# Slot sums of a two-tile transformer kernel shared between VectorE and TensorE, with gates by halves and routing spread

### Which function is being tuned?

```python
def peer(xn, wq, subkeys, u, v):
    q = (xt @ wq).reshape(T, 8, 2, 128)
    s1 = jnp.einsum('thd,nd->thn', q[:, :, 0], subkeys[0])
    s2 = jnp.einsum('thd,nd->thn', q[:, :, 1], subkeys[1])
    v1, i1 = lax.top_k(s1, 16)
    v2, i2 = lax.top_k(s2, 16)
    cand = (v1[..., :, None] + v2[..., None, :]).reshape(T, 8, 256)
    sc, ci = lax.top_k(cand, 16)
    idx = e1 * 128 + e2                      # e1, e2: the keys behind the 16 best
    gate = jax.nn.softmax(sc, axis=-1)
    def chunk(args):                         # 128 tokens at a time
        h = jax.nn.gelu(jnp.einsum('cd,chkd->chk', xc, u[ic]))
        return jnp.einsum('chk,chkd->cd', gc * h, v[ic])
...
h = h + peer(rmsnorm(h, ffn_norm), ...)
return rmsnorm(h, final_norm)
```

### What does the change do?

TensorE adds 16 of the first tile's slots (odd slots from 96 on) and 40 of the second tile's (every third below 120) in PSUM: ScalarE writes the identity, scaled by a slot's gates, into one of 16 places of `act32`, four matmuls multiply it with the row's four quarters, and VectorE adds the four PSUM banks to the residual at the end. Exponentials, GELU and gates are made for half the heads at a time. The first tile's second routing half moves from the second tile's first panel to its qkv panels 1 to 4, three steps to a unit; 24 steps of the second tile's first half go into the last four units of its last panel. In the second tile's wo, in and out panels more slots of the first tile are run. One landing place is lent to the weights from wo on only. The first tile's last norm is made while the second tile's slots run.

```diff
-                         ROUTE_LANDING: (first[1, ("qkv", 2)], first[1, ("kv",)]),
+                         ROUTE_LANDING: (first[1, ("wo", 0)], first[1, ("kv",)]),
...
-                slot_steps[name, u] = (u % 2) if name != ("qkv", 0) or u > 2 else 0
+                if name[0] in ("in", "out"):
+                    slot_steps[name, u] = int(u % 2 or u == 4)
+                elif name[0] == "wo":
+                    slot_steps[name, u] = 1
+                else:
+                    slot_steps[name, u] = (u % 2) if name != ("qkv", 0) or u > 2 else 0
...
+        PE_TILES = [[j for j in range(SLOTS) if (j % 3 == 1 and j < 120 if t else j % 2 and j >= 96)] for t in range(TT)]
+        diag = [act32[:, k, :] for k in range(DK)]
+        PE_BANKS = [(0, 1, 2, 3), (4, 5, 6, 7)]
...  # tensor, after the second tile's last scores
+            for t in range(TT):
+                for j in PE_TILES[t]:
+                    n = row_no(t, 1, j)
+                    q.wait_ge(*diag_made.at((t, j)))
+                    q.wait_ge(row_in[n % NROWS], 16 * (n // NROWS + 1))
+                    for b, bank in enumerate(PE_BANKS[t]):
+                        if j == PE_TILES[t][0]:
+                            wait_free(bank)
+                        mm = e.matmul(ps[bank][:, :], diag[diag_no(t, j) % DK], rows[n % NROWS][:, b * BANK:(b + 1) * BANK],
+                                      start=j == PE_TILES[t][0], stop=j == PE_TILES[t][-1], **nochk)
+                    mm.then_inc(*pe_added.tick((t, j)))
...  # scalar
+            def slot_weights(t, half):
+                cols = slice(half * HS, (half + 1) * HS)
+                q.wait_ge(*dotted.at((t, (half + 1) * HS - 1)))
+                q.wait_ge(*route_cut.at((t, half)))
+                e.activation(route[:, t, cols], route[:, t, cols], ACT.Exp).then_inc(*route_exp.tick((t, half)))
+                e.activation(hidden[:, t, cols], hidden[:, t, cols], ACT.Gelu_apprx_tanh).then_inc(
+                    *gelu_made.tick((t, half)))
+            def diagonals(t):
+                q.wait_ge(*used(1, ("wq", 1)))
+                for j in PE_TILES[t]:
...
+                    q.wait_ge(*gated.at((t, j // HS)))
+                    e.activation(diag[k % DK], ident, ACT.Copy, scale=route[:, t, j:j + 1]).then_inc(
+                        *diag_made.tick((t, j)))
...
+            diagonals(0)
+            slot_weights(1, 0)
+            out_square(0)
+            slot_weights(1, 1)
+            diagonals(1)
+            out_square(1)
...  # vector
+            def add_banks(t):
+                q.wait_ge(*pe_added.at((t, PE_TILES[t][-1])))
+                q.wait_ge(*added_row.at(added[t]))
+                for b, bank in enumerate(PE_BANKS[t]):
+                    at = resid[:, t, b * BANK:(b + 1) * BANK]
+                    e.tensor_tensor(at, ps[bank][:, :], at, ALU.add).then_inc(*added_row.tick(("banks", t, b)))
...
             def slots(t):
-                yield from slot_dots(t)
-                slot_gates(t)
-                yield from slot_sums(t)
+                for j, _ in enumerate(slot_dots(t)):
+                    if j == HS + 8:
+                        slot_gates(t, 0)
+                    yield
+                for j, _ in enumerate(slot_sums(t)):
+                    if j == 6:
+                        slot_gates(t, 1)
+                    yield
...  # first panel of the second tile
-                        route_steps(80 if u == 0 else 12)
+                        if u == 0:
+                            route_steps(0, SLOTS)
...  # heads(p), qkv panels 1 to 4
+                        if t:
+                            route_steps(1, 3)
...  # last panel, wq 1
+                    if t and u >= 4:
+                        for _ in range(6):
+                            next(last_routing[0], None)
...
-            for i, _ in enumerate(route_half(1, 0)):
+            for i, _ in enumerate(last_routing[0]):
                 if i % 4 == 3:
                     slot_tiles(1)
             for _ in first_slots:
                 pass
-            last_slots, last_route = slots(1), route_half(1, 1)
-            for _ in last_slots:
-                for _ in range(4):
-                    next(last_route, None)
...
+            for i, _ in enumerate(slots(1)):
+                for _ in range(4):
+                    next(last_routing[1], None)
+                if i == 24:
+                    add_banks(0)
+                if i == 96:
+                    final(0)
+                if i == SLOTS + SLOTS - len(PE_TILES[1]) - 5:
+                    add_banks(1)
+            final(1)
...  # gpsimd: what lets a row buffer go
+                elif before % SLOTS in PE_TILES[before // (2 * SLOTS)]:
+                    q.wait_ge(*pe_added.at((before // (2 * SLOTS), before % SLOTS)))
```

More of the change, by code:

```diff
@@ L404, in build @@
         chosen, route_cut, route_exp = signal("chosen"), signal("route_cut"), signal("route_exp")
+        gated, diag_made, pe_added = signal("gated"), signal("diag_made"), signal("pe_added")
         dotted, gelu_made, added_row = signal("dotted"), signal("gelu_made"), signal("added_row")
@@ L482, in build, with diag_no, row_no @@
         made = np.cumsum(list(slot_steps.values()))
-        ALL_DOTTED = list(slot_steps)[int(np.argmax(made >= SLOTS))]
+        DOTTED_AT = [list(slot_steps)[int(np.argmax(made >= (half + 1) * HS))] for half in range(2)]
+        PE_TILES = [[j for j in range(SLOTS) if (j % 3 == 1 and j < 120 if t else j % 2 and j >= 96)] for t in range(TT)]
+        diag = [act32[:, k, :] for k in range(DK)]
+        PE_BANKS = [(0, 1, 2, 3), (4, 5, 6, 7)]
+        LAST_ADDED = [("banks", 0, 3), (1, SLOTS - 1)]
+        def diag_no(t, j):
+            return t * len(PE_TILES[0]) + PE_TILES[t].index(j)
+        def row_no(t, which, j):
+            return (2 * t + which) * SLOTS + j
         def weigh_at(t, n):
@@ L977, in panel @@
                         at_u(u)
-                    if t and (name, u) == ALL_DOTTED:
-                        slot_weights(0)
+                    if t and (name, u) in DOTTED_AT:
+                        slot_weights(0, DOTTED_AT.index((name, u)))
             def evacuate(t, name, dst, banks, func=ACT.Copy, free=None):
@@ L1031, in queries, with out_square @@
                 return at_u
[L1033 to L1038, removed]
+            def slot_weights(t, half):
[8 more added lines that the diff above has]
+                for j in PE_TILES[t]:
+                    k = diag_no(t, j)
+                    if k >= DK:
+                        before = k - DK
+                        first_tiles = len(PE_TILES[0])
+                        q.wait_ge(*pe_added.at((0, PE_TILES[0][before]) if before < first_tiles
+                                               else (1, PE_TILES[1][before - first_tiles])))
+                    q.wait_ge(*gated.at((t, j // HS)))
+                    e.activation(diag[k % DK], ident, ACT.Copy, scale=route[:, t, j:j + 1]).then_inc(
+                        *diag_made.tick((t, j)))
+            def out_square(t):
+                q.wait_ge(*added_row.at(LAST_ADDED[t]))
+                e.activation(out_rows[t], resid[:, t, :], ACT.Square, accum_out=ms[:, t:t + 1]).then_inc(
+                    *out_squared.tick(t))
+                q.wait_ge(*out_squared.at(t))
+                e.activation(rs[:, t:t + 1], ms[:, t:t + 1], ACT.Sqrt, scale=1.0 / D, bias=eps_col).then_inc(
+                    *rooted.tick(("out", t)))
             def forward(t):
@@ L1120, in forward @@
                 for g in range(NG[t] + 2):
-                    if t and ("stick", g) == ALL_DOTTED:
-                        slot_weights(0)
+                    if t and ("stick", g) in DOTTED_AT:
+                        slot_weights(0, DOTTED_AT.index(("stick", g)))
                     if g >= 2:
@@ L1281, in forward @@
                         unit_copy(n - 1)
-                    if t and ("mixer", n) == ALL_DOTTED:
-                        slot_weights(0)
+                    if t and ("mixer", n) in DOTTED_AT:
+                        slot_weights(0, DOTTED_AT.index(("mixer", n)))
                     g, i = divmod(n, PER_A[t])
@@ L1465, in route_half @@
                 yield
-            def routing(t):
-                yield from route_half(t, 0)
-                yield from route_half(t, 1)
             def slot_dots(t):
@@ L1478, in slot_dots, with slot_gates @@
                     yield
[L1480 to L1492, removed]
-                q.wait_ge(*q.stepped())
+            def slot_gates(t, half):
+                q.wait_ge(*gelu_made.at((t, half)))
+                cols = slice(half * HS, (half + 1) * HS)
+                wt = route[:, t, cols].rearrange("p (h s) -> p h s", s=TOPK)
+                e.tensor_reduce(small[:, :], wt, AX.X, ALU.add).then_inc(*q.step())
+                q.wait_ge(*q.stepped())
+                e.reciprocal(small[:, :], small[:, :]).then_inc(*q.step())
```

(44 more changed lines are left out.)

### What did one profiled run look like?

One profiled execution on the slowest core, in us unless ns is written; L12 is line 12 of the kernel. 1 busy time (PEld: TensorE's weight loads), 2 busy tenths in 40 slices (PEclk: granted clock), 3 DMA queues, 4 the chain that ended last, 5 costly groups with the idle time before them and its releaser, 6 DMA issues.

```text
span 3014.1 us, 19121 instructions
## 1 busy us (share of the span) xinstructions
PE 1907.5 (63%) x6975; PEld 1221.4 (41%) x6975; DVE 2071.7 (69%) x2009; ACT 753.0 (25%) x887; POOL 933.0 (31%) x522
## 2 busy tenths in 40 slices
PE   6989999979878797899999979768700000000000
PEld 5877887767764345344444345654300000000000
DVE  5868888866769537333333344883599999999998
ACT  4767777746551103000000012220000000000000
POOL 0000000000000215011111111761148288888886
PEclk9999999989989899999999989569855555555555
DMA  6978999977378899999999997989979899999999
GB/s 247 350 271 321 396 360 362 363 260 277 138 279 304 356 421 370 422 421 422 422 421 422 412 375 282 361 315 393 357 292 415 294 398 422 422 401 422 422 419 376
DMA packets 160873, 1083.93 MB, mean 360 GB/s; under 512 B 17403, under 2 KB 25627, under 8 KB 32268
## 3 DMA queue, kind: packets, MB, share of 16 engines
q1 hardware_dynamic: 86844, 545.55, 46.5%
q0 software_dynamic: 73936, 537.17, 44.4%
HBM read 1080.51 MB, written 2.15 MB: 359 GB/s over the span
## 4 chain that ended last, share of the span: by engine, by line
PE 29%; DMA 25%; POOL 20%; DVE 15%; issue 6%; ACT 4%; SPq 0%; DVEq 0%; POOLq 0%; ACTq 0%
POOL row L1950 20%; DMA ring<-in_weights_dram 17%; PE ps L537 15%; PE ps L523 6%; DMA kv_mem<-in_weights_dram 5%; DVE resid L1502 3%; DVE w_lo L1350 3%; PE ps L528 3%; ACT w_hi L970 2%; DVE row L1476 2%; DMA work<-in_weights_dram 2%; PE ps L502 1%; DVE work L1408 1%; DMA row<-in_peer_u_dram,expert 1%; PE ps L805 1%
## 5 line engine op out<-in xcount | busy, mean ns | idle before, releaser
L1950 POOL DMA_INDIRECT row<-in_peer_u_dram,expert x256 | 411.8, 1609 | 1670.6 <-PE ps L537 903.6
L1476 DVE CUSTOM_DVE_ANT_0 row<-row,xn 128x2048 f32<-128x2048 f32 x256 | 585.1, 2290 | 475.3 <-PE ps L537 438.9
L1502 DVE SCALAR_TENSOR_TENSOR resid<-row,route,resid 128x2048 f32<-128x2048 f32 x256 | 601.7, 2350 | 100.4 <-PE ps L537 74.4
L1950 POOL DMA_INDIRECT row<-in_peer_v_dram,expert x256 | 517.4, 2021 | 347.8 <-DVE resid L1502 240.1
L1350 DVE TENSOR_TENSOR w_lo<-ring,w_hi 128x2048 fp32r<-128x2048 f32 (+2 forms) x196 | 436.2, 2228 | 119.6 <-ACT w_hi L970 80.4
L537 PE MATMUL ps<-ring,act 128*128 128x512 f32 (+1 forms) x1008 | 451.6, 599 | 30.7 <-DMA ring<-in_weights_dram 29.3
L970 ACT ACTIVATE w_hi<-ring 128x2048 fp32r<-128x2048 f32 (+2 forms) x196 | 366.1, 1868 | 191.9 <-DMA ring<-in_weights_dram 134.1
L537 PEld LDWEIGHTS ps<-ring,act 128*128 128x128 f32 x1008 | 191.1, 195 | 267.5 <-issue 209.8
L523 PE MATMUL ps<-w_hi,act_hi 128*128 128x512 f32 (+1 forms) x752 | 213.9, 407 | 17.5 <-ACT w_hi L970 12.4
L528 PE MATMUL ps<-w_lo,act_hi 128*128 128x512 f32 (+1 forms) x752 | 206.1, 396 | 2.3 <-DVE w_lo L1350 2.1
L523 PE MATMUL ps<-w_hi,act_lo 128*128 128x512 f32 (+1 forms) x752 | 205.4, 395 | 0.0
(11 more groups left out here) (202 smaller groups left out, 1923.6 us busy)
## 6 DMA issues: line engine op xcount, KB each, us to landing
ring<-in_weights_dram SPq DMA_DIRECT2D x326, 1024.0 KB, 7.4
resid<-in_weights_dram SPq DMA_DIRECT2D x56, 1024.0 KB, 7.0
kv_mem<-in_weights_dram SPq DMA_DIRECT2D x56, 1024.0 KB, 22.0
work<-in_weights_dram SPq DMA_DIRECT2D x30, 1024.0 KB, 20.4
hid<-in_weights_dram SPq DMA_DIRECT2D x12, 1024.0 KB, 9.8
ring<-in_weights_dram SPq DMA_DIRECT2D x14, 816.0 KB, 9.1
row<-in_peer_u_dram,expert POOLq DMA_INDIRECT x256, 9.0
kv_mem<-bias_rows SPq DMA_DIRECT2D x4, 1024.0 KB, 14.3
```

The lines of the kernel that those rows point to most:

```text
L1476: e.tensor_tensor_reduce(out=rows[s][:, :], in0=rows[s][:, :], in1=xn[:, :], scale=1.0, scalar=0.0, op0=ALU.mult, op1=ALU.add, accum_out=h ...
L1502: e.scalar_tensor_tensor(resid[:, t, :], rows[s][:, :], route[:, t, j:j + 1], resid[:, t, :], ALU.mult, ALU.add).then_inc(*added_row.tick( ...
L1950: e.indirect_dma_start(rows[s][:, :], None, tables[which], bass.IndirectOffsetOnAxis(ap=expert[:, t, j:j + 1], axis=0)).then_inc(row_in[s] ...
```

### How fast was the old version?

| what | before |
|---|---|
| median of 3 runs | 3010.92 us (3010.33 to 3016.14) |
| profiled execution: its time, its span | 3015.9 us, 3014.1 us |
| TensorE matmul | 1907.5 us busy, 63% |
| VectorE | 2071.7 us busy, 69% |
| ScalarE | 753.0 us busy, 25% |
| GpSimd | 933.0 us busy, 31% |
| DMA | 1083.93 MB, mean 360 GB/s |
| L1476 DVE dot products, 256 | 585.1 us, 2290 ns each |
| L1502 DVE slot sums, 256 | 601.7 us, 2350 ns each |
| L537 PE 128x512 f32 matmul, ring and act | 599 ns each |

### What was expected?

The prediction took row gathers, that is DMA, to bound the kernel after the first tile's forward pass, so only idle DMA could be won. Its terms, 15 + 5 + 2.4 - 1.5, about 21 us, gave 2990 us, range 2974 to 3008 us.

### Faster or slower?

Slower: a run takes 1.3% more time than it did.

The changed kernel takes 3053.69 us (median of 3 runs, 3053.2 to 3054.59) against 3010.92 us: a ratio of 1.0134, 95% interval 1.0113 to 1.0154 (the two medians alone give 1.0142). It is slower by about 43 us. The profiled execution has a span of 3052.6 us against 3014.1 us.

The account below looks back on a forecast made before the run.

Parts of the forecast that it names:

- Gathers bound the tail: After the first tile's forward pass, row gathers were said to bound the kernel: about 2.47 us each, DMA share 1.01.
- relieving VectorE does not help there by itself: In the last sums, taking work off VectorE was said to win nothing by itself.
- VectorE idling for rows: Sign read in the last sums: VectorE's 122 sums take 286.9 of 300 us and it idles for rows.
- 24 sums of the first tile, pulled forward into the second tile's panels, move DMA time and cancel: Slot steps pulled into the wo, in and out panels move about 60 us of DMA time from tail to middle, no gain.
- 15 us won after the last panel: From 2175 to 2250 us DMA idles 18 us; earlier routing and 16 sums on TensorE were to take back 15 us.
- 5 us from spreading the first tile's routing: Spreading the second routing half removes TensorE's 27 us wait for scaled heads; 8.5 us of DMA idles there, 5 us taken.
- 1.5 us lost by the later landing place: Lending the landing place to weights only from wo was estimated to cost 1 to 2 us, 1.5 in the sum.
- 2.4 us from finishing the first tile early: At the kernel's end, finishing tile 0 early was to take one 2.35 us multiply off.
- the strongest way to end slower: Second tile's 40 TensorE rows hold buffers 4.8 against 2.35 us; half the difference each costs 49 us, end near 3039; slower 0.11.
- about 21 us of gain: Whole-kernel sum of the terms, 15 + 5 + 2.4 - 1.5, giving 2990 us.

### Why was the prediction wrong?

**The main cause.** The second tile's slot sums lost 54 us because TensorE holds the row buffers of its 40 rows too long for a chain of five. In the changed kernel the 128 gathers of that stage start over 371.5 us, 2.93 us each; with only these 40 sums put back on VectorE they start over 317.4 us, 2.50 us each, and the kernel takes 2999.97 us, 0.46% faster than before (ratio 0.9954, 0.9927 to 0.9981) where the change was 1.34% slower. With the 40 sums left on TensorE and three more buffers they start over 319.2 us, and the kernel takes 2994.61 us. So it is the hold of buffers, and neither TensorE's work nor its reading beside the transfers. How much is due to the hold itself and how much to the fixed order of the gathers, no run separates.

Five buffers at 2.485 us a row (1 MB at 422 GB/s) make a round of 12.4 us. Before, a row used 8.9 us of it from issue to landing (median) and 2.35 us on VectorE, 11.3 us: a freed buffer waited about 1.1 us for its next gather. The line on the landing in the kernel before, from 2690 to 2990 us:

```profile
DMA to landing us min/median/max: 7.5/8.9/9.8
```

About a third of the rows now take 3.67 us or 5.1 to 6.7 us on TensorE, by turns, in place of 2.35, the median time to landing is 10.1 us, and the round grows to 14.6 us (5 x 2.93). Followed row by row through the two traces (slots 10 to 114, means), the round grew by 2.3 us: the time to landing by 1.3, the hold by 0.8, the wait of a freed buffer for its gather by 0.2. So the longer hold itself is the smaller part. As gathers start in order, the one that waits for TensorE also keeps back those whose buffers are free; DMA runs short (242 GB/s in the 4.8 us after one such wait), and the gathers then start in a bunch, three within 3 us. The queue waited 111.3 us for TensorE and 65.5 us for VectorE in 320 us.

The time to landing is no fixed cost: it includes the queueing behind other gathers. With eight buffers and all the second tile's sums on VectorE its median was 16.4 us, and with 2.35 us that again falls only 1.1 us short of the round of 19.9 us. Yet there 40 rows on TensorE cost nothing: 685.1 us from the second tile's first gather to the end with them and without. An estimate of the room goes by the shortest landing, 7.5 us in the kernel before: with the 2.35 us it leaves 2.6 us of the round of five, less than the 4.4 us by which the longest rows on TensorE exceed 2.35 us, and 10 us of the round of eight.

**Point by point.**

- *Gathers bound the tail, and relieving VectorE does not help there by itself.* Right: with eight buffers DMA moves 422 GB/s in the second tile's sums whether VectorE makes all of them or two thirds, and the loss is DMA time left idle (355 GB/s). The line read as a sign of it, VectorE idling for rows, says less: of its 17.0 us of idle time in 300 us of last sums only 1.9 us were spent waiting for rows, so at 2.35 of 2.49 us a row it was near its own limit too.
- *24 sums of the first tile, pulled forward into the second tile's panels, move DMA time and cancel.* Right: before, 68 of the first tile's sums had started when the last panel ended, and 92 now; it ends 57.9 us later, against 60 forecast for the rows alone.
- *15 us won after the last panel, by routing earlier and by 16 of the first tile's sums on TensorE.* Right, and somewhat more: from the last panel's end to the second tile's first gather it was 167.1 us and is 88.1, 79 less; 24 rows at 2.485 us are 60 of it, so 19 us are won. About 15 of them come from the 16 sums: with no sum on TensorE the same stretch took 102.8 us. In the medians these sums show as 11 us (3011.26 us without any sum on TensorE, 2999.97 us with the first tile's 16).
- *5 us from spreading the first tile's routing, 1.5 us lost by the later landing place.* TensorE's wait for the scaled heads went from 27.2 to 10.3 us, and DMA between 950 and 1000 us went from a share of 0.83 to 1.00. From 1000 to 1200 us it fell, from 1.01 and 0.94 to 0.96 and 0.91 for each 100 us, 8 us of idle DMA given back. The two terms made 3.5 us together. The last panel ends 1.7 us earlier than 24 rows explain, but its end lies between 2215.2 and 2224.3 us in the five kernels that do the same work up to it, so a gain of this size cannot be seen there. No run separates the two.
- *2.4 us from finishing the first tile early.* Wrong, though small. Before, the multiply that makes the first tile's last norm ran from 3004.87 to 3007.22 us while ScalarE squared the second tile, so it was off the chain. From the end of the last sum to the end of the last multiply it was 4.9 us and is 6.2: a table load of 1.28 us now stands between ScalarE's square and its root. These are the end of the kernel with only the second tile's sums put back:

```profile
2978.46 12.26 DVE L1555 SCALAR_TENSOR_TENSOR resid<-row,route,resid 128x2048 f32<-128x2048 f32 x5
...
2990.75 1.91 ACT L1088 ACTIVATE kv_mem<-resid 128x2048 f32<-128x2048 f32 x1 [317.95 <-DVE resid L1555]
2992.57 0.19 ACT L1088 ACTIVATION_READ_ACCUMULATOR kv_mem<-resid 128x1 f32 x1
2992.77 1.28 ACT L1091 ACT_TABLE_LOAD   x1
2994.07 0.29 ACT L1091 ACTIVATE stat<-stat 128x1 f32<-128x1 f32 x1
2994.39 0.16 DVE L1992 RECIPROCAL stat<-stat 128x1 f32<-128x1 f32 x1 [3.67 <-ACT stat L1091]
2994.59 2.35 DVE L1995 SCALAR_TENSOR_TENSOR kv_mem<-resid,stat,kv_mem 128x2048 f32<-128x2048 f32 x1
```

- *The step that failed: the sum gave the second tile's sums on TensorE no price.* They stood only in the strongest way to end slower: a row held for 4.8 us in place of 2.35, half the difference lost for each of 40 rows, 49 us more and an end near 3039 us; slower got a chance of 0.11. They cost 54 us, 1.35 us a row. The price was near, in part by luck. The 4.8 us came from four matmuls of 0.6 us at a granted clock of 0.50 throughout; the trace has eight records a row and a granted clock of 0.78 in that stage, 20 rows took 3.67 us and 20 took 5.1 to 6.7 us, and their mean is 4.8 us. That half the difference would be lost was an assumption; it was 0.55 of it. That the gather queue before waited for a buffer only once in 300 us (4.4 us) said no more than that VectorE's 2.35 us fitted. By the estimate above a hold of 4.8 us would just have filled the round (7.5 + 4.8 = 12.3 of 12.4 us), and the longer rows overfill it.
- *The rest of the sum, about 21 us of gain.* With the 40 sums put back on VectorE the kernel gained about 14.5 us (2999.97 us, against 3014.52 for the kernel before on the same chip). In the profiled executions the second tile's first gather came 16.3 us earlier, and 3.5 us were given back after it. In the changed kernel that gather came 21.1 us earlier; as it lay between 2300.7 and 2311.7 us in the four kernels that do the same work up to it, the match with 21 is luck.

### What carries over to other kernels?

Before work moves to an engine that holds each buffer longer, add up the round of its buffers: the shortest time to landing plus the longest hold, against buffers times the transfer's period. Here that is 7.5 + 6.7 = 14.2 us, over the 12.4 us of five buffers and under the 19.9 us of eight, an estimate that this one case bears out. The median time to landing will not do, since queueing fills the round with five buffers and with eight alike. If a slower holder breaks the sum, give it more buffers first (here three idle places of another ring were enough), or leave the work where it is. And a helper engine pays where the first engine is the limit: here 16 sums moved beside the routing won about 11 us, 40 sums moved where DMA was the limit lost 54.

### What did the runs show of the hardware?

- The length of a gather's instruction on GpSimd is no fixed cost. With all the second tile's sums on VectorE and DMA at 420 GB/s its mean there is 2.18 us, one gather every 2.50 us; in the changed kernel its mean in that stage is 1.18 us and its median 0.94 us, for gathers behind a wait (2702.08) and for gathers right after another (2710.37) alike. What sets it, no run here shows.
- One row on TensorE (four 128x512 f32 matmuls, which show as eight records) takes 3.67 us when the engine had idled 0.8 to 2.3 us before it, and 5.1 to 6.7 us when it had idled 6.4 to 7.0 us (the changed kernel's rows from 2700 us on, where the two take turns). The granted clock was 1.00, 2.4 GHz, from 2709.6 to 2713.1 us, inside a row of the first kind, and 0.50, 1.2 GHz, from 2702.1 to 2706.0 us, at the start of one of the second kind. So a hold on TensorE varied with the engine's own gaps, and these were waits for rows (147.2 us between 2690 and 3010 us).
